# Strassen feed-forward kernel: products summed from PSUM on VectorE, one set of weight sums moved to GpSimd, pool maps moved by one group

**Trace summary.** The page is one execution under the profiler, slowest core; times in us unless marked ns, Lnnn a source line. Parts: engine busy times, 40 slices in busy tenths (PEclk is TensorE's granted clock), DMA queues, the critical chain, the costliest instruction groups (busy, mean ns, idle before and its releaser), DMA issues.

```text
span 1288.4 us, 24531 instructions; the slowest of 8 cores (1269.6 to 1288.4 us)
## 1 busy us (share of the span) xinstructions
PE 1144.7 (89%) x6378; PEld 599.5 (47%) x6378; DVE 834.3 (65%) x1158; ACT 362.1 (28%) x781; POOL 653.0 (51%) x731
## 2 busy tenths in 40 slices
PE   6778988998979899979999878889899989797997
PEld 5333433443444444556676643334344435344443
DVE  4658777655666765556576545876765656766747
ACT  4312222212222222324454432222212122222213
POOL 3748484635555655324333435665756345746512
PEclk8889998999989999989999888999999989898999
DMA  8666576654653542981121249362535353536223
GB/s 202 116 116 110 96 122 116 89 92 62 83 83 54 96 71 51 142 140 26 26 50 26 61 66 139 58 99 46 102 50 99 50 98 68 97 66 115 50 50 148
DMA packets 91804, 110.61 MB, mean 86 GB/s; under 512 B 49184, under 2 KB 49440, under 8 KB 91680
## 3 DMA queue, kind: packets, MB, share of 16 engines
q0 software_dynamic: 39264, 75.64, 37.2%
q1 hardware_dynamic: 52272, 33.21, 10.6%
q10 hardware_dynamic: 144, 0.20, 0.0%
HBM read 163.36 MB, written 10.03 MB: 135 GB/s over the span
## 4 chain that ended last, share of the span: by engine, by line
PE 72%; issue 8%; DVE 8%; DMA 6%; POOL 4%; ACT 1%; DVEq 0%; SPq 0%; POOLq 0%; ACTq 0%
PE ps L1460 31%; PE ps L1521 23%; PE ps L1543 5%; PE ps L1420 4%; PE ps L1495 4%; PE ps L1585 3%; DMA wts<-ffn_up 2%; PE ps L1561 2%; DVE wts L1248 2%; DVE hp L1202 2%; DMA wts<-ffn_down 1%; POOL scr L1000 1%; DMA ncp<-tx 1%; DVE xres L1286 1%; POOL wts L985 1%
## 5 line engine op out<-in xcount | busy, mean ns | idle before, releaser
L1521 PE MATMUL ps<-wts,at 128*128 128x512 bf16 x1408 | 336.8, 380 | 15.0 <-DVE xres L1286 15.0
L1460 PE MATMUL ps<-hT,wts 128*128 128x512 bf16 x1248 | 310.6, 392 | 20.2 <-DVE scr L1265 13.7
L1286 DVE SCALAR_TENSOR_TENSOR xres<-ps,xres 128x512 f32<-128x512 f32 x270 | 182.6, 687 | 132.9 <-PE ps L1521 132.2
L985 POOL TENSOR_TENSOR wts<-wts 128x512 bf16<-128x512 bf16 x197 | 238.9, 1235 | 4.4 <-DMA wts<-ffn_gate 4.4
L1460 PE MATMUL ps<-tx,wts 128*128 128x512 bf16 x936 | 228.1, 386 | 8.9 <-DVE at L1274 8.9
L1521 PEld LDWEIGHTS ps<-wts,at 128*128 128x128 bf16 x1408 | 137.1, 98 | 181.3 <-issue 20.1
L1460 PEld LDWEIGHTS ps<-hT,wts 128*128 128x128 bf16 x1248 | 124.4, 100 | 176.6 <-issue 41.6
L1248 DVE TENSOR_TENSOR wts<-wts 128x512 bf16<-128x512 bf16 x197 | 178.6, 952 | 18.1 <-DMA wts<-ffn_up 18.1
L971 POOL TENSOR_TENSOR scr<-scr 128x512 f32<-128x512 f32 x78 | 102.0, 1308 | 145.3 <-ACT scr L1073 144.7
L1265 DVE TENSOR_TENSOR scr<-scr,ps 128x512 f32<-128x512 f32 x156 | 107.1, 687 | 100.2 <-PE ps L1460 98.8
L1460 PEld LDWEIGHTS ps<-tx,wts 128*128 128x128 bf16 x936 | 92.7, 99 | 125.0 <-issue 19.7
(11 more groups left out here) (86 smaller groups left out, 983.8 us busy)
## 6 DMA issues: line engine op xcount, KB each, us to landing
wts<-ffn_down POOLq DMA_DIRECT2D x44, 512.0 KB, 9.6
wts<-ffn_gate POOLq DMA_DIRECT2D x43, 512.0 KB, 6.2
wts<-ffn_up POOLq DMA_DIRECT2D x43, 512.0 KB, 6.1
xres<-xp SPq DMA_DIRECT2D x16, 512.0 KB, 6.3
yp<-xres SPq DMA_DIRECT2D x16, 512.0 KB, 2.8
wts<-w_in POOLq DMA_DIRECT2D x3, 768.0 KB, 9.3
wts<-w_out POOLq DMA_DIRECT2D x1, 2048.0 KB, 21.4
gbc<-norm_ffn SPq DMA_DIRECT2D x2, 512.0 KB, 10.4
```

Of the source, the lines that this page charges most:

```text
L985: e.tensor_tensor(out=blkw(u.P, 0, o), in0=blkw(u.P, 0, a), in1=blkw(u.P, 0, b), op=op).then_inc(p_wc, 1)
L1286: e.scalar_tensor_tensor(out=xs_, in0=ps[bank_of[u]][:, 0:512], scalar=0.5, in1=xs_, op0=ALU.mult, op1=ALU.add).then_inc(v_res, 1)
L1460: ins = e.matmul(ps[bank][:, :], lhsT=blkw(u.P, u.mat, W_OF[u.m])[:, 128 * k:128 * (k + 1)], rhs=rhs_of(h, u.m)[:, k, :], start=(u.m in (3 ...
L1521: ins = e.matmul(ps[bank_of[u]][:, 0:n], lhsT=a, rhs=wd(P)[:, j, c0:c0 + n], start=(k == 0), stop=(k == len(mm) - 1))
```

**Timings so far.**

| what | before |
|---|---|
| time, median of 3 runs (lowest to highest) | 1302.88 us (1285.78 to 1305.4) |
| profiled execution: its time, and its span on the slowest core | 1290.14 us, 1288.4 us |
| span of the 8 cores | 1269.6 to 1288.4 us |
| granted TensorE clock, share of full speed, slowest core | 0.952 |
| TensorE busy | 1144.7 us (89%) |
| VectorE busy | 834.3 us (65%) |
| GpSimd busy | 653.0 us (51%) |
| ScalarE busy | 362.1 us (28%) |

**Computes.**

```python
def swiglu(h, w_gate, w_up, w_down):
    return (jax.nn.silu(h @ w_gate) * (h @ w_up)) @ w_down

def layer_step(x, ...):
    x = x + 0.5 * swiglu(rmsnorm(x, norm_ffn1), ffn1_gate, ffn1_up, ffn1_down)
    h = rmsnorm(x, norm_mix)
    proj = h @ w_in                        # [B | C | u | p], 512 columns each
    y_conv = B * (causal 3-tap convolution of C * u)
    d = trailing mean of p over 2, 4, 8 or 16 positions, minus p   # per group of 128 channels
    y_pool = (d @ pool_w[group]) * pool_scale
    x = x + concat(y_conv, y_pool) @ w_out
    x = x + 0.5 * swiglu(rmsnorm(x, norm_ffn2), ffn2_gate, ffn2_up, ffn2_down)
    return rmsnorm(x, norm_final), ...     # and the new states
```

**Change tried.** In the Strassen pairs, GpSimd no longer adds product 3 to product 4 and no longer multiplies SiLU(gate) by up. ScalarE copies product 4 only; VectorE adds product 3 to that copy straight from PSUM (the new unit VW). For the up matrix VectorE writes the two last differences back into their PSUM banks and multiplies them from there with SiLU(gate) into `at`. The weight sums change hands: those of gate go from GpSimd to VectorE, those of up from VectorE to GpSimd, and their places in the list move; the load of the pair after next's up weights now stands ahead of GpSimd's sums. Products 5 wait for VectorE's sum instead of two copies by ScalarE, and products 3 and 4 of the up matrix wait for the last multiply. The plain pairs use their banks in another order, with three down units instead of two at each of four places. In the mixer the pool maps of a group (PM and the copy behind them, MP) are put after the first convolution of the next group, the pool means after the group's last one.

```diff
@@ -203,32 +204,31 @@
 
         put((PR, P, 0, 4), (PR, P, 0, 3))
         dn()
-        put((PR, P, 0, 1))
+        put((PR, P, 0, 1), (VW, P, 0))
         dn()
         put(*self.tail)
-        sum_of(0, 5, 2)
         dn()
         put((PR, P, 0, 5), (VV, P, 0))
         put(*self.load(P + 2, "g"))
-        sum_of(1, 5, 2, 1)
         if P == 21:
             put((LM, "i0"), (LM, "i1"))
+        sum_of(0, 5, 2, 1)
         dn()
         put((PR, P, 0, 2))
+        sum_of(0, 7, 6)
         put(*steps[1:])
         if h % 2 and P % NPAIR == 1:
             put((TC, h, 5))
         dn()
         put((PR, P, 1, 4), (PR, P, 1, 3))
         dn()
-        sum_of(0, 1, 7, 6)
-        put((PR, P, 1, 1))
+        put((PR, P, 1, 1), (VW, P, 1))
         dn()
         put((PR, P, 0, 6), (PR, P, 0, 7), (VC, P, 0, 22), (VC, P, 0, 11))
+        put(*self.load(P + 2, "u"))
+        sum_of(1, 5, 2, 1, 7, 6)
         dn()
         put((PR, P, 1, 5), (VV, P, 1))
-        put(*self.load(P + 2, "u"))
-        sum_of(1, 7, 6)
         put(*steps[:1])
         dn()
         put((PR, P, 1, 2), (MU, P, 12), (MU, P, 21))
...
@@ -251,9 +251,9 @@
 
         P = NPAIR * h
         tok = 128 * pass_tiles(h)[0]
-        gu = [(GU, P, jj, tok + 512 * k, 512) for k in range(2) for jj in range(2)]
+        gu = [(GU, P, jj, tok + 512 * k, 512, k * (1 - jj)) for k in range(2) for jj in range(2)]
         tail, self.tail = self.tail, []
-        d = [downs[2 * k:2 * k + 2] for k in range(4)]
+        d = [downs[3 * k:3 * k + 3] for k in range(4)]
         w = [[(WC, P + 1, mat, k) for mat in range(2)] for k in (5, 2, 1, 7, 6)]
         if P:
             self.add(gu[0], *tail, gu[1], (TC, h, 0), *d[0], (TC, h, 2), *w[0], (TC, h, 4))
...
@@ -418,46 +418,46 @@
             before = MIX_ORDER[k - 1] if k else None
             tiles = mix_tiles(before) if k else []
             final = k == len(MIX_ORDER) - 1
-            if final:
-                self.pool_in(g, 0), self.pool_in(g, 1)
-                self.add((LM, "first2"))
-                self.pool_copy(g, 0)
             if k:
+                if final:
+                    self.maps(before)
+                    self.maps_out(before)
                 self.conv(g, 0)
                 self.behind(g, 0, CA, TB)
-                if not final:
-                    self.pool_in(g, 0)
-                    self.pool_copy(g, 0)
                 self.halo(g, 1)
+                if final:
+                    self.pool_in(g, 0), self.pool_in(g, 1)
+                    self.add((LM, "first2"))
+                    self.pool_copy(g, 0), self.pool_copy(g, 1)
+                else:
+                    self.maps(before)
+                    self.maps_out(before)
                 self.behind(g, 0, CB)
                 if due is not None:
                     self.add(*norm(due, 0))
                     due = None
+                self.conv(g, 1)
+                self.behind(g, 1, CA, TB)
+                self.halo(g, 2)
+                if not final:
+                    self.pool_in(g, 0)
+                    self.pool_copy(g, 0)
+                self.behind(g, 1, CB)
                 if not final:
                     self.pool_in(g, 1)
-                self.conv(g, 1)
-                self.behind(g, 1, CA, TB)
-                self.pool_copy(g, 1)
-                self.mean(g, 0), self.mean(g, 1)
-                self.halo(g, 2)
-                self.behind(g, 1, CB)
-                if not final:
+                    self.pool_copy(g, 1)
                     self.out(before, 0, 0)
-                    self.mean(g, 2)
                     self.out(before, 0, 1)
-                    self.mean(g, 3)
-                else:
-                    self.mean(g, 2), self.mean(g, 3)
-            else:
-                self.pool_in(g, 0)
-                self.pool_copy(g, 0)
-                self.pool_in(g, 1)
-                self.pool_copy(g, 1)
             if k < 4:
                 self.add((SQ, 12 + k))
             self.conv(g, 2)
             self.behind(g, 2, CA, TB)
             self.halo(g, 3)
+            if k == 0:
+                self.pool_in(g, 0)
+                self.pool_copy(g, 0)
+                self.pool_in(g, 1)
+                self.pool_copy(g, 1)
             if k and not final:
                 self.add((SQ, tiles[0]))
             self.behind(g, 2, CB)
...
@@ -467,20 +467,13 @@
                 self.add((GB, 2, 0))
             if k == 3:
                 self.add((LD, "gbc3"))
-            if k == 0:
-                for gi in range(4):
-                    self.mean(g, gi)
             if len(tiles) > 1:
                 self.out(before, 1, 0)
                 self.out(before, 1, 1)
                 due = tiles[1]
-            if k:
-                self.maps(g)
             self.conv(g, 3)
             self.behind(g, 3, CA, TB)
-            if not k:
-                self.maps(g)
-            self.maps_out(g)
+            self.mean(g, 0), self.mean(g, 1)
             if not final and MIX_ORDER[k + 1] != 8:
                 self.halo(MIX_ORDER[k + 1], 0)
             self.behind(g, 3, CB)
...
@@ -488,9 +481,12 @@
                 self.add(*norm(tiles[0], 0))
             if due is not None:
                 self.add((SQ, due))
+            self.mean(g, 2), self.mean(g, 3)
             if final:
                 self.out(before, 0, 0)
                 self.out(before, 0, 1)
+                self.maps(g)
+                self.maps_out(g)
                 self.add((SQ, 16), *norm(16, 0))
             if g == 8:
                 self.add((LD, "states"))
...
@@ -964,25 +960,12 @@
                 elif type(u) is LM and u.what == "pool":
                     e.wait_ge(s_down, DN1)
                     e.dma_start(out=poolw[:, :, :], in_=pool_w.rearrange("p (g d) -> p g d", g=4)).then_inc(q_pool, 16)
-                elif type(u) is PR and u.m == 3:
-                    q = plan.seq_of[u.P, u.mat]
-                    s3, s4 = scratch(u.P, u.mat)
-                    e.wait_ge(a_copy, 2 * q + 2)
-                    e.tensor_tensor(out=s3, in0=s3, in1=s4, op=ALU.add).then_inc(p_w, 1)
-                elif type(u) is VC and u.mat == 1:
-                    S = plan.seq_of[u.P, 1] // 2
-                    k = 2 * S + (1 if u.x == 22 else 2)
-                    j, t0 = (1, 512) if u.x == 22 else (0, 0)
-                    e.wait_ge(a_s11, k)
-                    e.wait_ge(v_c, 2 * (2 * S + 1) + (1 if u.x == 22 else 2))
-                    e.tensor_tensor(out=aT[:, u.P % 4, j, t0:t0 + 512], in0=scratch(u.P, 0)[u.x == 22],
-                                    in1=scratch(u.P, 1)[u.x == 22], op=ALU.mult).then_inc(p_mc, 1)
-                elif type(u) is WC and u.mat == 0:
+                elif type(u) is WC and u.mat == 1:
                     a, b, op, o = W_SUM[u.k]
-                    wait_raw(e, u.P, 0)
+                    wait_raw(e, u.P, 1)
                     if u.k in (6, 7):
-                        e.wait_ge(p_wc, WC_NO[u.P, 0, 2 if u.k == 6 else 5])
-                    e.tensor_tensor(out=blkw(u.P, 0, o), in0=blkw(u.P, 0, a), in1=blkw(u.P, 0, b),
+                        e.wait_ge(p_wc, WC_NO[u.P, 1, 2 if u.k == 6 else 5])
+                    e.tensor_tensor(out=blkw(u.P, 1, o), in0=blkw(u.P, 1, a), in1=blkw(u.P, 1, b),
                                     op=op).then_inc(p_wc, 1)
                 elif type(u) is PX:
                     sample, tok0, N, S, T, H = geom(u.g)
...
@@ -1056,21 +1039,20 @@
                     if u.P == 22:
                         e.wait_ge(s_map, plan.count[PM])
                         e.wait_ge(v_mean, plan.count[DT])
-                    e.activation(out=sbuf(4 + u.n % 2)[:, 0:u.N], in_=ps[2 * (u.n % 2)][:, 0:u.N],
+                    e.activation(out=sbuf(4 + u.n % 2)[:, 0:u.N], in_=ps[2 * u.bk][:, 0:u.N],
                                  func=AF.Silu).then_inc(a_silu, 1)
                     standard_before += 1
-                elif type(u) is PR and u.m in (3, 4):
+                elif type(u) is PR and u.m == 4:
                     q = plan.seq_of[u.P, u.mat]
-                    S = q // 2
-                    e.wait_ge(s_prod, products[u.P, u.mat, u.m])
-                    if u.mat == 0 and S >= 2:
-                        e.wait_ge(p_mc, 2 * (S - 2) + 2)
-                    elif u.mat == 1 and S >= 1:
-                        e.wait_ge(p_mc, 2 * (S - 1) + 2)
+                    e.wait_ge(s_prod, products[u.P, u.mat, 4])
+                    if u.mat == 0 and q >= 4:
+                        e.wait_ge(v_mc, q - 2)
+                    elif u.mat == 1 and q >= 2:
+                        e.wait_ge(v_w, q - 1)
                     if u.P in (23, 24):
                         e.wait_ge(q_st[3], 16)
                         e.wait_ge(v_mix, LASTMIX)
-                    e.activation(out=scratch(u.P, u.mat)[u.m - 3], in_=ps[2 * u.mat + u.m - 3][:, :],
+                    e.activation(out=scratch(u.P, u.mat)[1], in_=ps[2 * u.mat + 1][:, :],
```

(94 more changed lines are left out.)

**Estimate beforehand.** It took TensorE, busy for 89% of the span, with VectorE (8%) and GpSimd (4%) on the chain that ended last. Gains of 28.6, 7.0 and 17 us, 53 us in all, led to 1250 us, range 1212 to 1292 us.

**Effect.** New time over old: 0.9254, so faster.

The changed kernel takes 1195.58 us (median of 4 runs, 1194.95 to 1196.96), the kernel before 1295.45 us (median of 4, 1285.78 to 1305.4). The ratio is 0.9254 with a 95% interval of 0.917 to 0.9337. The gain is then 92 us (1288.0 to 1195.6). The profiled executions span 1288.4 and 1195.1 us, a difference of 93.3 us.

The account below looks back on a forecast made before the run.

Parts of the forecast that it names:

- the sums fall from 952 to 420 ns: VectorE's 197 weight sums, taken to stall while GpSimd works, fall from mean to median time, giving VectorE back 105 us.
- 156 new operations from PSUM: VectorE's queue: two steps taken from GpSimd, 78 of each, at 687 ns add 107 us to VectorE.
- the long wait of TensorE for the addition of product 1: TensorE's largest single wait, on VectorE's addition queued among weight sums: 28.6 us in four pieces, counted as gained.
- the sum of what the change gives back on the path: Three terms counted on the path: 28.6 us, 7.0 us and 17 us, 53 us in all.
- 7.0 us that it waited for the means of the pool maps: Mixer: the pool maps' wait for the means, 7.0 us, counted as gained on the path.
- a third of the 52 us that GpSimd held on the chain: GpSimd's 4% of the chain that ended last: a third of its 52 us, 17 us, counted as gained.
- VectorE's busy time, forecast as about even: VectorE over the whole kernel: 107 us of new PSUM operations against 105 us back from the sums.
- The way to a time that is not faster: Products 5 wait for VectorE; if both sets of sums still coincide, 107 us on the path gives 1357 us.

**Why the prediction was right in its direction and too small.**

**The main cause.** VectorE no longer stands still on operations that read both inputs from SBUF, the core's own memory, while GpSimd computes. In the kernel before, 97 of VectorE's 197 weight sums met a GpSimd operation of over 0.3 us in the trace and took 1503 ns in the mean; the 100 that met none took 418 ns, none above 420 ns. After, 28 met one, and the mean of all is 437 ns. With one line moved, so that both engines add weights at the same moment, the changed kernel took 1259.4 us instead of 1195.6 us. The two halves of the change do this together: GpSimd lost 200 us of product steps (the addition of product 3 to product 4 and the multiply of SiLU(gate) by up), and the sums that it keeps run at another moment than VectorE's. With the sums alone put back to their old engines and places the changed kernel took 1219.9 us; with GpSimd kept busy besides, by 157 us of sums for which no product waits, 1251.5 and 1257.2 us. The mean of these two lies 59 us above 1195.6 us, of 92 us that the change gains (1288.0 to 1195.6).

The Trainium skill says of this, on its page "SBUF — State Buffer", section "Who interferes with whom", that a VectorE instruction with two SBUF inputs contends with a GpSimd instruction that reads SBUF, and that one with at most one SBUF input, outside the 2-port perf modes, does not; by its section "Summary: rules for kernel authors" the second to issue is blocked until the first finishes. The traces agree on who is held: in the kernel before, VectorE's additions with one input in PSUM took 686 ns in the mean where they met GpSimd and 682 where they did not. They differ in how long: the operation is not always released when one GpSimd instruction ends, as the last section tells.

**Right: the direction and the mechanism.** The forecast was that the sums fall from 952 to 420 ns, 105 us off VectorE; they fell to 437 ns, 103.7 us of busy time. It was that 156 new operations from PSUM cost 107 us; the addition and the multiply cost 53.2 + 53.7 = 106.9 us. It was that the long wait of TensorE for the addition of product 1 goes; it went from 28.6 to 2.5 us.

**Wrong: what was counted on the path.** The time was forecast at 1250 us with a range down to 1212 us; it is 1195.6 us. The step that failed is the sum of what the change gives back on the path: 28.6 us that TensorE waited for the addition of product 1, 7.0 us that it waited for the means of the pool maps, and a third of the 52 us that GpSimd held on the chain, 53 us in all. Measured are 92 us, or 93.3 us between the profiled spans: 67.7 us less idle and 25.6 us less busy time of TensorE. (The 53 us were taken from 1302.9 us; from 1288.0 us the same sum gives 1235 us.) It took TensorE's waits where they carried the right name and left out the rest.
- All of TensorE's idle time fell by 67.7 us (143.7 to 76.0), not by 53. A stalled VectorE is waited for under many names: TensorE's wait for the residual additions went from 15.0 to 2.7 us, the one for the last subtractions from 13.7 us to none. The normalisation alone went from 1909 to 1301 ns, 31 us of VectorE that the sum did not hold; VectorE's busy time, forecast as about even, fell by 39 us (834.3 to 795.1).
- TensorE's busy time fell by 25.6 us for the same matmuls: 512-column matmuls of one group went from 392 to 380 ns in the mean, at 379 ns in the median both times, and the granted clock of the slowest core rose from 0.952 to 0.982. With the two sets of sums made to meet again it was back at 1145.5 us, at a granted clock of 0.961. The sum had no term for it.
- The plain pairs' bank order and the down units' places had no term either. Undone together they cost 35 us (1230.6 us), with the changed sums and products in place: the load of the down weights, asked for later, kept TensorE waiting 18.9 us in two places. In the kernel before this wait was 12.0 us, and the trace showed it ahead of the forecast.

**Wrong in itself: the pool maps.** TensorE's wait for the means, of which the forecast counted 7.0 us as gained, did not go: it was 13.1 us before (7.0 in one line of the waits and 6.1 in another) and is 23.4 us after (19.1 and 4.3). The mixer's stretch became only 2.6 us shorter (median of the cores), and with its old order the kernel took 1201.5 us, 6 us more.

**The way to a time that is not faster**, by the forecast, was that the two engines' sums still meet and 107 us of new VectorE work come on top, for 1357 us. That number is 1250 + 107, so it keeps the 28.6 us of stalls as gained although in this case the stalls stay. With the sums made to meet, VectorE was busy for 894.8 us instead of 795.1, and the time was 1259.4 us: still faster than before. The banks and down units, worth 35 us when undone alone, and the mixer's order, worth 6 us, are still in that kernel; how the rest divides is not shown.

**What does not follow.** That the new places of the sums are enough: alone, in the kernel before, they gave 1273.6 us, a gain of 16 us only, although VectorE's sums fell to 574 ns. GpSimd's product steps then stood in its queue behind five sums, and VectorE and ScalarE waited 57.4 and 71.2 us for them. The other half alone, the product steps taken from GpSimd in the kernel before, was not tried.

**What stays open.** The parts undone (59 for sums and GpSimd's steps, 35 for banks and down units, 6 for the mixer) add up to 100 us where the change gains 92; they overlap by some us, and the bank order (16 us) and the down units (25 us) overlap too. How the GpSimd part divides between its addition and its multiply was not tried, nor what ScalarE's 78 copies less are worth.

**What to carry to other kernels.**

Where VectorE and GpSimd both work from SBUF, compare the mean of a short VectorE operation with its median: here a mean of twice the median was the sign that it was held up, and the gain from taking GpSimd's work to another moment, or one of VectorE's inputs to PSUM, was larger than the waits that name this operation. Before adding up a gain, go through every part of a diff, also those that look like housekeeping: the place of down units set when a load was asked for. And when work moves to another queue, look at what stands behind it there.

**What the runs showed of the hardware that was not expected.**

One VectorE instruction can be held over several GpSimd instructions in a row. In the kernel before, a sum of 420 ns took up to 5407 ns while GpSimd's own take 1149 ns in the median, and one normalisation took 6.19 us instead of 1.27 us, until four operations of GpSimd (1.27 us and, three together, 3.36 us) had ended.

Which of the two began first mattered, with an exception. Of the VectorE sums and normalisations of the kernel before that began at least 0.1 us ahead of the GpSimd operation that they met, the nine that began while GpSimd was not issuing a load were not held at all. Of the twelve that began while it was issuing one, nine were held until four GpSimd operations had ended; the normalisation above is one of them, begun 0.53 us ahead. Why these lost their place is not shown.

In the other direction little happened: GpSimd's sums had medians of 1149 to 1161 ns in all ten kernels, met or not, and single ones took up to 2.19 us. Their means stayed between 1169 and 1335 ns, while those of VectorE's sums ranged from 423 to 968 ns.
